# Router steps reordered with the gather's rounding in halves, and expert 7 as the last job with its rows placed on chip

## The diff under test

The router's products of the first half of the features for the first 128 tokens come ahead of the last transposes. VectorE norms the first 128 rows ahead of the logits and the others behind `chosen`; the gate arithmetic moves behind the first gather. The ranks are released one step earlier, and the gathered rows are released, rounded and used in two halves, each of four of the eight groups of 128 features.

The job list now has expert 0 first, then experts 1 to 6 with any further jobs, and expert 7 last. The loop is written as a first body, a loop and a last body. In the last job nothing is fetched for a job after it. Its output rows are split to hi and lo in halves, and a transposed selection matrix (`row_of`, made in job 0) multiplies them on TensorE to the place of their tokens; VectorE adds these with one gate, and the stores are four of 128x512. The gathers from `y_slots` and the adding of what they bring take place during the last job. Expert 7 writes no rows to `y_slots`, whose last block of 128 rows is cleared with the others.

```diff
-        JOB_COUNT = 15
+        JOB_LAST = 15
         def job_loops(eng, body):
-
-            with eng.Fori(0, NE) as j:
+            body(Job(0), first=True)
+            eng.wait_ge(rt_done, 1)
+            n_last = eng.value_load(job_list[0:1, JOB_LAST:JOB_LAST + 1], min_val=NE - 1, max_val=NE + 2)
+            with eng.Fori(1, n_last) as j:
                 body(Job(j))
-            eng.wait_ge(rt_done, 1)
-            n_over = eng.value_load(job_list[0:1, JOB_COUNT:JOB_COUNT + 1], min_val=0, max_val=3)
-            with eng.If(n_over > 0):
-                with eng.Fori(0, n_over) as k:
-                    body(Job(k + NE), further=True)
+            body(Job(n_last), last=True)
...
+            def job_loads(job, first=False, last=False):
+
+                if first:
+                    expert = 0
+                elif last:
+                    expert = NE - 1
+                else:
+                    expert = sp.value_load(job_list[0:1, bass.ds(job.j, 1)], min_val=0, max_val=NE - 1)
                 gate_up_pair(job, expert, 2, 0)
                 with sp.Fori(0, 2) as i:
                     for c in range(1, 4):
                         for q in (0, 2):
                             gate_up_pair(job, expert, q, c, i * 3 + c, i)
-                sp.wait_ge(x_sent, 16 * 2 * NB)
-                sp.wait_ge(gather_mm, job.j + 1)
-                sp.dma_start(x_slot[:, :], x_slots[bass.ds((job.j + 1) * P, P), :]).then_inc(x_slot_in, 16)
+                if not last:
+                    sp.wait_ge(x_sent, 16 * 2 * NB)
+                    sp.wait_ge(gather_mm, job.j * 2 + 2)
+                    sp.dma_start(x_slot[:, :], x_slots[bass.ds((job.j + 1) * P, P), :]).then_inc(x_slot_in, 16)
                 for d in range(0, FE_KC // 2, 2):
                     load_expert_pair(job.down(d), a["down"][bass.ds(expert, 1), d:d + 2].rearrange("o s p n -> p (o s) n"))
-                after = Job(job.j + 1)
-                sp.wait_ge(rt_done, 1)
-                expert = sp.value_load(job_list[0:1, bass.ds(after.j, 1)], min_val=0, max_val=NE - 1)
-                gate_up_pair(after, expert, 0, 0)
+                if not last:
+                    after = Job(job.j + 1)
+                    sp.wait_ge(rt_done, 1)
+                    expert = sp.value_load(job_list[0:1, bass.ds(after.j, 1)], min_val=0, max_val=NE - 1)
+                    gate_up_pair(after, expert, 0, 0)
...
+            for c in range(2):
+                for b in range(NB):
+                    sp.wait_ge(sum_done, c * NB + b + 1)
+                    sp.dma_start(out[0, b * P:(b + 1) * P, c * 512:c * 512 + 512], x[:, b, c * 512:c * 512 + 512]).then_inc(out_done, 16)
+            sp.wait_ge(out_done, 16 * 2 * NB)
...
+            def router_products(c, b):
+                pe.wait_ge(ht_done, 2 * c + 2)
+                for k in range(4 * c, 4 * c + 4):
+                    ins = nc.tensor.matmul(acc[:, b, 0:NE], h_t[:, k, b * P:b * P + P], router[:, k, :],
+                                           start=k == 0, stop=k == KC - 1)
+                return ins
+
+            pe.wait_ge(router_scaled, 1)
+            router_products(0, 0)
             x_transposes(TR_H, 1, 6)
-            pe.wait_ge(router_scaled, 1)
-            for c in range(2):
-                pe.wait_ge(ht_done, 2 * c + 2)
-                for b in range(NB):
-                    for k in range(4 * c, 4 * c + 4):
-                        ins = nc.tensor.matmul(acc[:, b, 0:NE], h_t[:, k, b * P:b * P + P], router[:, k, :],
-                                               start=k == 0, stop=k == KC - 1)
+            router_products(0, 1)
+            for b in range(NB):
+                ins = router_products(1, b)
             ins.then_inc(rt_mm, 1)
             pe.wait_ge(rt_rank_in, 1)
             nc.tensor.matmul(acc[:, 2, 0:NE], before[:, :], chosen[:, 0, :], start=True, stop=True)
             nc.tensor.matmul(acc[:, 2, 8:8 + NE], ones[:, :], chosen[:, 0, :], start=True, stop=False, skip_group_check=True)
-            nc.tensor.matmul(acc[:, 2, 8:8 + NE], before[:, :], chosen[:, 1, :], start=False, stop=True, skip_group_check=True)
+            nc.tensor.matmul(acc[:, 2, 8:8 + NE], before[:, :], chosen[:, 1, :], start=False, stop=True, skip_group_check=True).then_inc(rt_rank, 1)
             nc.tensor.matmul(acc[:, 3, 0:NE], ones[:, :], chosen[:, 0, :], start=True, stop=False)
             nc.tensor.matmul(acc[:, 3, 0:NE], ones[:, :], chosen[:, 1, :], start=False, stop=True).then_inc(rt_rank, 1)
             def gather_first():
                 pe.wait_ge(pick_done, 1)
-                pe.wait_ge(h_done, 1)
+                pe.wait_ge(h_done, 2)
                 for k in range(KC):
                     for b in range(NB):
                         ins = nc.tensor.matmul(tb[:, k // 4, (k % 4) * P:(k % 4) * P + P], h_tok[:, b, k * P:k * P + P],
                                                pick[:, b, :], start=b == 0, stop=b == NB - 1)
-                ins.then_inc(gather_mm, 1)
+                    if k % 4 == 3:
+                        ins.then_inc(gather_mm, 1)
...
-                pe.wait_ge(xs_lo_done, j + 1)
-
                 def chunk(c, first, i=0):
                     jc = j * FE_CHUNKS + (i * 3 + c)
                     pe.wait_ge(e_silu, jc + 1)
                     for q in range(2):
+                        if first:
+                            pe.wait_ge(xs_lo_done, j * 2 + (q + 1))
...
+                        if not last:
+                            slot_transposes(j + 1)
+                    if first and d == 7:
+                        pe.wait_ge(last_pick, 1)
+                        for b in range(NB):
+                            ins = transpose(tb[:, 3, b * P:b * P + P], pick[:, b, :])
+                        ins.then_inc(last_pick_tr, 1)
...
+            def place_rows(y, event, c):
+                pe.wait_ge(event, c + 1)
+                for b in range(NB):
+                    o = (acc, tb)[c][:, b, :]
+                    ins = nc.tensor.matmul(o, row_of[:, b, :], y[:, 4 * c:4 * c + 4, :].rearrange("p k t -> p (k t)"), start=y is xs_hi, stop=y is xs_lo)
+                    if y is xs_lo:
+                        ins.then_inc(placed, 1)
+
+            pe.wait_ge(row_of_done, 1)
+            place_rows(xs_hi, y_hi_done, 0)
+            place_rows(xs_lo, y_lo_done, 0)
+            place_rows(xs_hi, y_hi_done, 1)
+            place_rows(xs_lo, y_lo_done, 1)
...
+                for i in range(2):
+                    act.wait_ge(gather_mm, job * 2 + (i + 1))
+                    nc.scalar.copy(xs_hi[:, 4 * i:4 * i + 4, :], tb[:, i, :].rearrange("p (k t) -> p k t", t=P)).then_inc(xs_hi_done, 1)
...
+                if not last:
+                    after = Job(j + 1)
+                    for q in range(2):
+                        split_slot(after.gate_up(q, 0))
+                    y_out(job, first)
+                else:
+                    wait_multiplied(act, job.down(FE_KC // 2 - 1))
+                    for c in range(2):
+                        nc.scalar.copy(xs_hi[:, 4 * c:4 * c + 4, :], acc[:, 2 + c, :].rearrange("p (k t) -> p k t", t=P)).then_inc(y_hi_done, 1)
...
-            pool.wait_ge(h_done, 1)
+            pool.wait_ge(h_done, 2)
...
-            n_over = pool.value_load(job_list[0:1, JOB_COUNT:JOB_COUNT + 1], min_val=0, max_val=3)
-            pool.wait_ge(y_sent, n_over * 16 + NE * 16)
+            n_last = pool.value_load(job_list[0:1, JOB_LAST:JOB_LAST + 1], min_val=NE - 1, max_val=NE + 2)
+            pool.wait_ge(y_sent, n_last * 16)
...
+            def h_rows(b):
+                V.scalar_tensor_tensor(h_tok[:, b, :], x[:, b, :], rr[:, b:b + 1], gain_row[:, :], ALU.mult, ALU.mult).then_inc(h_done, 1)
+
+            h_rows(0)
             dve.wait_ge(rt_mm, 1)
...
+            h_rows(1)
+            not_chosen = slot_f[:, 3, :, :]
+            dve.wait_ge(rt_rank_in, 1)
+            step(V.tensor_scalar(not_chosen, chosen[:, :, :], -1000.0, 1000.0, ALU.mult, ALU.add))
+            settle()
+            dve.wait_ge(rt_rank, 1)
+            step(V.tensor_tensor(rank[:, :, :], acc[:, 2, 0:2 * NE].rearrange("p (b e) -> p b e", b=NB), not_chosen, ALU.add))
+            settle()
             for b in range(NB):
-                ins = V.scalar_tensor_tensor(h_tok[:, b, :], x[:, b, :], rr[:, b:b + 1], gain_row[:, :], ALU.mult, ALU.mult)
-            ins.then_inc(h_done, 1)
+                ins = V.tensor_scalar(pick[:, b, :], iota[:, :], rank[:, b, 0:1], None, ALU.is_equal)
+            ins.then_inc(pick_done, 1)
+            dve.wait_ge(rt_rank, 2)
+            V.tensor_copy(over[:, 7, :], acc[:, 3, 0:NE]).then_inc(rt_counts, 1)
+
+            def gather_out(job):
+                for i in range(2):
+                    dve.wait_ge(xs_hi_done, job * 2 + (i + 1))
+                    k4 = slice(4 * i, 4 * i + 4)
```

(158 more changed lines are left out.)

## The computation

```python
def moe_ffn(x, norm_g, w_router, w_gate, w_up, w_down):
    h = rmsnorm(x, norm_g).reshape(-1, D_MODEL)
    logits = (h @ w_router).astype(jnp.float32)
    top_val, top_idx = lax.top_k(logits, TOP_K)
    gates = jax.nn.softmax(top_val, axis=-1)
    combine = jnp.sum(jax.nn.one_hot(top_idx, N_EXPERTS, dtype=jnp.float32)
                      * gates[..., None], axis=1)
    y = jnp.zeros(h.shape, jnp.float32)
    for e in range(N_EXPERTS):
        y = y + combine[:, e:e + 1] * swiglu(h, w_gate[e], w_up[e], w_down[e]).astype(jnp.float32)
    return y.astype(x.dtype).reshape(x.shape)
...
# caller, layer 1:
x = x + moe_ffn(x, ffn_norm[l], moe_router[e], moe_w_gate[e], moe_w_up[e], moe_w_down[e])
# D_MODEL = 1024, SEQ = 256, N_EXPERTS = 8, TOP_K = 2, D_FF_EXPERT = 3584
```

## Where the time went without the edit

| | |
|---|---|
| median of 3 executions | 1663.74 us (1659.64 to 1665.05) |
| profiled execution, its time | 1660.71 us |
| profiled execution, its span | 1658.8 us |
| granted TensorE clock, mean | 0.982 |
| PE busy | 1594.3 us (96%) |
| DVE busy | 1243.1 us (75%) |
| ACT busy | 1083.7 us (65%) |
| POOL busy | 39.4 us (2%) |
| DMA | 475.05 MB, mean 286 GB/s |
| first matmul of job 0, last of job 7 | 680.76 us, 1639.03 us |

### Profiler output for the unedited kernel

One profiled execution on the slowest core, in us unless ns is written; L12 is line 12 of the kernel. 1 busy time (PEld: TensorE's weight loads), 2 busy tenths in 40 slices (PEclk: granted clock), 3 DMA queues, 4 the chain that ended last, 5 costly groups with the idle time before them and its releaser, 6 DMA issues.

```text
span 1658.8 us, 20567 instructions
## 1 busy us (share of the span) xinstructions
PE 1594.3 (96%) x7664; PEld 1327.9 (80%) x7664; DVE 1243.1 (75%) x1063; ACT 1083.7 (65%) x1005; POOL 39.4 (2%) x79
## 2 busy tenths in 40 slices
PE   7989999999899989899999999999999999999995
PEld 5879999778678867778888888888888888888884
DVE  5995446476457554589789898888898997997995
ACT  5555444455556555577777877877777877777773
POOL 0000000000000000610000000000000000000000
PEclk9999999999999999799999999999999999999998
DMA  7105565545465532499999999999999999999996
GB/s 304 66 1 167 177 211 212 203 175 209 171 235 200 194 109 95 168 395 391 374 364 387 379 388 376 368 391 365 369 398 380 364 390 364 373 387 367 383 378 228
DMA packets 67478, 475.05 MB, mean 286 GB/s; under 512 B 5475, under 2 KB 5987, under 8 KB 15844
## 3 DMA queue, kind: packets, MB, share of 16 engines
q1 hardware_dynamic: 63362, 465.23, 73.8%
q10 hardware_dynamic: 2914, 4.96, 0.8%
q0 software_dynamic: 1152, 4.19, 0.7%
HBM read 467.03 MB, written 15.73 MB: 291 GB/s over the span
## 4 chain that ended last, share of the span: by engine, by line
PE 83%; DVE 8%; ACT 3%; DMA 3%; issue 2%; ACTq 0%; POOLq 0%; POOL 0%; SPq 0%; DVEq 0%
PE acc L816 17%; PE acc L811 16%; PE acc L812 16%; PE acc L505 9%; PE acc L510 9%; PE acc L506 9%; PE tb L494 4%; DVE sb_conv_t L1398 4%; DVE sb_w_lo L1311 2%; ACT sb_w_hi L878 2%; DMA sb_raw<-in_gate_up 1%; PE acc L719 1%; PE tb L743 1%; DMA sb_raw<-in_down 1%; PE tb L745 1%
## 5 line engine op out<-in xcount | busy, mean ns | idle before, releaser
L1311 DVE TENSOR_TENSOR sb_w_lo<-sb_raw,sb_w_hi 128x2048 fp32r<-128x2048 f32 (+2 forms) x434 | 957.5, 2233 | 280.1 <-ACT sb_w_hi L878 279.2
L878 ACT CAST sb_w_hi<-sb_raw 128x2048 fp32r<-128x2048 f32 (+2 forms) x434 | 801.0, 1867 | 298.7 <-PE acc L510 118.6
L811 PE MATMUL acc<-sb_w_hi,sb_xs_hi 128*128 128x512 f32 x896 | 355.7, 397 | 3.7 <-DVE sb_xs_lo L1625 2.5
L812 PE MATMUL acc<-sb_w_hi,sb_xs_lo 128*128 128x512 f32 x896 | 350.2, 391 | 0.0
L505 PE MATMUL acc<-sb_w_hi,sb_xt_hi 128*128 128x512 f32 (+1 forms) x672 | 246.2, 368 | 1.4 <-DVE sb_xt_lo L1349 1.1
L506 PE MATMUL acc<-sb_w_hi,sb_xt_lo 128*128 128x512 f32 (+1 forms) x672 | 243.7, 364 | 0.0
L816 PE MATMUL acc<-sb_w_lo,sb_xs_hi 128*128 128x512 f32 x896 | 241.5, 391 | 1.7 <-DVE sb_w_lo L1311 1.7
L811 PEld LDWEIGHTS acc<-sb_w_hi,sb_xs_hi 128*128 128x128 f32 x896 | 168.8, 188 | 41.1 <-ACT sb_w_hi L878 4.5
L816 PEld LDWEIGHTS acc<-sb_w_lo,sb_xs_hi 128*128 128x128 f32 x896 | 166.9, 188 | 41.5 <-DVE sb_w_lo L1311 6.9
L812 PEld LDWEIGHTS acc<-sb_w_hi,sb_xs_lo 128*128 128x128 f32 x896 | 169.0, 189 | 33.9
L811 PE MATMUL acc<-sb_w_hi,sb_aet_hi 128*128 128x512 f32 x448 | 175.1, 391 | 0.0
(11 more groups left out here) (204 smaller groups left out, 1114.5 us busy)
## 6 DMA issues: line engine op xcount, KB each, us to landing
sb_raw<-in_gate_up SPq DMA_DIRECT2D x113, 2048.0 KB, 9.7
sb_raw<-in_down SPq DMA_DIRECT2D x56, 2048.0 KB, 9.8
sb_raw<-in_fixed SPq DMA_DIRECT2D x31, 2048.0 KB, 7.6
sb_raw<-in_fixed SPq DMA_DIRECT2D x16, 1376.0 KB, 6.0
sb_bias_t<-in_bias SPq DMA_DIRECT2D x16, 384.0 KB, 3.6
sb_x_slot<-x_slots SPq DMA_DIRECT2D x8, 512.0 KB, 10.5
y_slots<-sb_y_e ACTq DMA_DIRECT2D x8, 512.0 KB, 8.1
sb_raw<-in_fixed SPq DMA_DIRECT2D x2, 1024.0 KB, 8.5
```

The source lines that it names most:

```text
L811: nc.tensor.matmul(o, xh[:, k0 + kk, :], wh[:, kk, col], start=first and kk == 0, stop=False)
L812: nc.tensor.matmul(o, xl[:, k0 + kk, :], wh[:, kk, col], start=False, stop=False)
L878: nc.scalar.copy(w_hi[:, slab.ring, 0:n], raw[:, slab.raw, 0:n]).then_inc(hi_done, 1)
L1311: V.tensor_tensor(w_lo[:, slab.ring, 0:n], raw[:, slab.raw, 0:n], w_hi[:, slab.ring, 0:n].bitcast(f32), ALU.subtract).then_inc(lo_done, 1)
```

## Expected

TensorE was taken to bound the jobs, leaving router and tail to shorten: 5.0 + 11.8 + 0.9 - 2.0 = 15.7 us less, so 1648 us, with 1642 to 1655 us in 8 of 10 cases.

## On the chip

New time over old: 0.9865, so faster.

The changed kernel took 1641.08 us (median of 4, 1639.55 to 1642.54) beside 1664.03 us for the kernel before (median of 4): 0.9865 of its time, 95% interval 0.9852 to 0.9879, or 22.9 us less.

A forecast was written before the change was run, and what follows sets the result against it.

The forecast's parts named there:

- The step that failed: Eight jobs, 680.76 to 1639.03 us: TensorE bounds them, 119.8 us each, nearly all matmuls; the change takes no slab away.
- slot transposes: Last job: eight slot transposes are dropped, 0.9 us less.
- contention: Jobs: gather beside weight loads with DMA engines full, say 1 us; four VectorE adds in the down part, perhaps 1 us.
- The router: Stretch before the first expert matmul where TensorE has no slab: products, norming and rounding changes together 5 us less.
- products moved ahead: Router: four of 16 product pieces move into idle time ahead of the last transposes, worth 1.2 us.
- the norming of rows moved away: Router: half the norming moves into the wait for logits, gate steps go behind the gather, about 1.4 us.
- the rounding behind the gather: Gather to first expert matmul: with halves, rounding hides under the gather and the first slab, 2.5 us less.
- The tail: Last matmul to span's end: 19.8 us of store, gather and adds in series become some 8 us, 11.8 less.
- Given back: Jobs: 2 MB gather beside weight loads, say 1 us; four adds of 1.28 us in the down part, perhaps 1 us.
- The other side: Job boundaries: dynamic list and third body hold up loads, 3 us for each of eight jobs, 24 us, 1672; slower: 0.02.

The follow-up runs named there:

- the router's and the table part alone: Kernel before with the router's new order, gathered rows in halves and one small Silu activation ahead of ScalarE's job loop, old output path: 1649.78 us, 0.9919.
- the router's part alone: Kernel before with the router's new order and the rounding of gathered rows in halves; its loop, output path and tail as before: 1658.90 us, 0.9953.

## Looking back

### Why the prediction was wrong: the jobs lost two table loads each

The forecast was 1648 us with a range from 1642, the measurement 1641.08 us, where the kernel before took 1664.03. Most of the gain is what was forecast: 12.5 us at the end, where the last job's rows no longer go through HBM, and 5.8 us around the router. One stretch was taken as fixed that wasn't, the eight jobs, and it has the larger part of the 7 us that were missing: they became 4.2 us shorter, mainly as ScalarE no longer loads function tables in them.

- **The step that failed: the jobs can't become shorter, as they are nearly all matmuls and no slab is taken away.** The forecast had them 1.1 us longer in sum (0.9 us less for slot transposes, 2 us more for contention). They became 4.2 us shorter. In the kernel before ScalarE loaded two tables of 1.28 us at the start of each job, one ahead of the first rounding of weights and one ahead of Silu, because the loop was entered with Exp's table and came round with Silu's. Those 2.6 us made ScalarE late with the rounded weights: in every job but the first the third and fourth slab (a slab is 1 MB of weights) started 2.87 and 3.36 us behind the slab ahead of them instead of 2.72, which is 0.8 of the 0.9 us a job. With the first job's body written ahead of the loop both ways in carry Silu's table, and no job behind the first loads one. Writing that body ahead of the loop in the kernel before, and nothing else, gave 118.5 us a job in the middle of the loop in place of 119.4, and 1657.4 us; one Silu activation ahead of the loop gave the same 118.5 us and 1657.1 us, against 1665.7 us for the kernel before beside both; and an Exp activation in each job of the changed kernel but the first brought 119.4 us back. Seven jobs by 0.88 us are 6.2 us. The trace of the kernel before had shown it: two groups of eight table loads in a kernel of eight jobs. The Trainium skill, "ScalarE activation tables: per-element evaluation and per-set limits", section "Table sets in the compiler and the runtime", has it that table loads are placed block by block. The traces agree in that a load stands inside the loop's body and is run in every pass. They show too that it hangs on what comes ahead of the body: the same body has two loads behind Exp and none behind Silu.

- **The router: 5.0 us forecast, 5.8 us measured, right in kind.** From the last residual add to the first expert matmul the time fell from 21.8 to 16.0 us, in the changed kernel and again with this part alone. The forecast had 1.2 us for products moved ahead, 1.4 us for the norming of rows moved away, and 2.5 us for the rounding behind the gather. Measured are 1.0 us up to the logits, 1.6 us from there to the gather, and 3.2 us from the gather's start to the first expert matmul. The norming of the first 128 rows isn't all hidden in the wait for the logits: the products ended at 668.96 us, the norming ran from 668.37 to 669.65, and the logits followed at 669.57, so some 0.6 us of it are on the path. Behind the gather the 2.5 us went as forecast, and the gather itself was 0.7 us shorter. The first slab multiplies right behind it while the second half is rounded. One gain there had not been seen, and it falls into the jobs' stretch: in the kernel before TensorE idled 2.5 us behind the gather and then ran the first slab at a granted clock of 0.52, in 4.27 us; without the gap the clock is 1.00 and the slab takes 2.81 us.

- **The tail: 11.8 us forecast, 12.5 us measured, right.** Store, gather and adds in series, 19.8 us, became rounding, placing, four adds and the last store, 7.2 us. With the router's and the table part alone and the old output path, this stretch was still 20.1 us, and the kernel stood at 0.9919 of its time; the whole change is at 0.9865.

- **Given back: 1 us for the gather and 1 us for the adds forecast; 1.4 and about nothing measured.** With the gathers and the adds of the last job left out (the output then lacks these sums) that job was 1.4 us shorter, and all of it lay in three slabs behind the gathers (3.08, 3.27 and 3.36 us apart, where 2.85, 2.72 and 2.72 are usual). The forecast took the price from ten us in which TensorE lost 0.8 us beside the scatter in the first job; by the distances of slabs that scatter costs 1.6 us in the kernel before (3.69 and 3.36 us where 2.72 are usual), so the price was read too low. The four adds of 1.28 us in the down part moved no matmul: there the slabs came 2.72 us apart with the adds between them.

- **The other side, 3 us a job for the list and the third body, did not come at the jobs' boundaries.** A job with both in it took 118.51 us, to the hundredth what it took with the old list and old loop once the table loads were gone. But loads were held up once, in the first job. Counted from the last residual add ahead of the router, GpSimd's scatter of the rows began after 64.2 us in place of 47.7; with the router's part alone it began after 57.2, so the new order and the longer arithmetic for the new list both have a share. The load of the second job's rows waits for the scatter, and the down weights of the first job stand behind that load in SyncE's queue: SyncE issued no load for 12.3 us, and between 750 and 754 us the DMA engines moved 203 GB/s where some 380 are usual. The slabs behind it came late.

Together, from the traces: 5.8 us in the router, 4.2 us net in the jobs, and 12.5 us in the tail: 22.6 us, against 22.9 us between the medians. For the jobs the terms are 6.2 us of table loads, 0.9 us of slot transposes and 1.5 us of a slow first slab, less 1.4 us for the gathers, which makes 7.2 us. The profiled execution has 3 us less than that. In it five distances between slabs of the first job (3.00, 3.42, 3.38, 4.17 and 3.36 us) were 3.3 us longer in sum than usual and two of the second job (3.70 and 3.38) 1.6 us, and transposing the selection matrix cost 0.25 us; the kernel before had lost 1.6 us behind its own scatter and some 0.7 us in single slabs. The five late slabs come right behind SyncE's wait of 12.3 us. In two other runs with the router's new order and the changed list, where this wait was 10.0 and 10.1 us, slabs in the same place were late by only 1.0 and 1.1 us. That the wait is the cause is read from the order of events; no run took it away alone, and why it is 2 us longer in this execution is open.

### What to carry to other kernels

Before taking a stretch as bound by one engine's work, multiply the work out (here 42 slabs of 2.72 us, 114.2 us, and the transposes) and look for what repeats once in each pass of the loop: a group whose count is the number of passes is a cost by itself. An activation ahead of a loop, of the set with which the body ends, keeps table loads out of every pass; so does a peeled first pass. A read that leaves the tail for a stretch with full DMA engines can be cheap, if it comes early enough for the ring of buffers to catch up: 2 MB cost 1.4 us here, while the store and the gather took 12.7 us in series at the end (1640.31 to 1653.06). And where a load waits for another engine, look at what stands behind it in the same queue: here the down weights stood behind a load that waited 12.3 us for GpSimd. Issuing them ahead of it is the next thing to try; no run here has done so.

### What the hardware showed that was not expected

A table load took 1,283 ns in every case, as two groups of instructions of the kernel before have it (count, busy us, mean ns, idle ahead):

```profile
L878 ACT ACT_TABLE_LOAD x8 | 10.3, 1283 | 7.7 <-DMA sb_raw<-in_gate_up 4.5 <-issue 3.2
L1203 ACT ACT_TABLE_LOAD x8 | 10.3, 1283 | 1.0 <-PE acc L816 0.9
```

The Trainium skill, "ScalarE: Activation LUTs", section "What ACT_TABLE_LOAD costs", has about 1,283 ns as well and adds about 1,380 ns of draining for a switch. The first number agrees. The second doesn't show here: in one of the middle jobs of the kernel before the rounding ended at 1048.95, the load began at 1048.96, and Silu at 1050.26.

TensorE's clock fell after a short gap, as the busy time by window of the kernel before around its first expert matmul has it (stretch, length, busy us of TensorE first, granted clock third from the end):

```profile
672.00:678.20 6.20, 6.20 (x32) 6.02 (x32) 0.00 (x1) 0.00 (x0) 4.43 (x22) 0.59 0.00 0
678.20:680.70 2.50, 0.01 (x1) 0.00 (x0) 1.22 (x1) 2.42 (x3) 1.84 (x11) 0.95 0.01 3
680.70:684.00 3.30, 3.24 (x8) 2.62 (x9) 1.50 (x1) 1.77 (x1) 2.69 (x8) 0.52 0.00 0
```

and of the kernel after:

```profile
673.80:679.40 5.60, 5.60 (x32) 5.54 (x32) 0.87 (x3) 0.59 (x1) 3.81 (x19) 0.62 0.00 0
679.40:682.30 2.90, 2.90 (x16) 2.42 (x15) 1.18 (x5) 2.39 (x2) 2.07 (x11) 1.00 0.02 6
```

The gather ran mostly at 1.2 GHz in both (mean 0.59 and 0.62 of 2.4 GHz), and the clock rose toward its end (in the kernel before it is 0.50 up to 677 us and 0.99 from 677 to 678). With 2.5 us of idle behind it, TensorE had 1.2 GHz again for the first expert slab; with none it kept 2.4 GHz. The other traces have the same two cases: with only the table loads taken out and the 2.5 us of idle left, the first slab took 4.24 and 4.34 us; with the router's part alone it took 2.83 us at a clock of 1.00. The 1.5 us that this is worth came with the removal of the wait, without a line of the change that names it.
